# Sharing the sixteen expert rows of a job: VectorE adds six of them instead of four, and the trunk matmuls are dealt out anew behind them

## The chip, the cores and the metric

The kernel runs on one core of one Trainium2 chip. The metric is the device time of one execution in microseconds; the median of three runs of the kernel before is 2108.47 us.

## What is computed

One inference step of a one-layer decoder trunk on 544 tokens (512 of a prompt, 32 of samples), followed by a PEER layer: for each token, eight heads choose 16 of 16384 single-neuron experts each, gather one row of `u` and one row of `v` for each chosen expert, and add `w * v`. All is float32. The part that matters here is the last one:

```python
def _peer_block(xb, w_q, sub_keys, u_tab, v_tab):
    q = (xb @ w_q).reshape(tb, PEER_HEADS, 2, PEER_HALF)
    s = jnp.einsum('thpc,pkc->thpk', q, sub_keys)
    sv, si = lax.top_k(s, PEER_TOPK)
    ...                                   # best 16 of the 16 x 16 sums: experts, gate
    u = u_tab[experts]
    act = jax.nn.gelu(jnp.einsum('thkd,td->thk', u, xb), approximate=False)
    w = gate * act
    return jnp.einsum('thk,thkd->td', w, v_tab[experts])
```

## The kernel before

The first 600 us or so compute the trunk for all tokens as far as the gates, and finish it for the first 256 tokens. Then the row phase begins. It consists of `NJ` = 34 jobs, one for each pair of a tile of 128 tokens and a head (the 32 sample tokens take two jobs). A job has 16 rows, numbered j = 0 to 15; a row is one expert for each of 128 tokens. Counted through, row g is row j = g % 16 of job n = g // 16, so that there are 544 rows. Below, (n, j) names a row by its job and place.

What happens to a row:

- GpSimd (line 628) gathers it: one indirect DMA that brings 128 pieces of 8 KB, the expert's `u` and `v` side by side. The rows lie in a ring of `RING` = 10 slots; gather g waits until row g - 10 has been used up, in strict order (`V_USERS` says by whom, line 625). Ring slots 0 to 3 lie in the tensor called lower, 4 to 9 in upper, so a gather's output tells its slot.
- VectorE (`dot`, line 1789) multiplies its `u` half with the tokens and sums.
- After every fourth dot (`GROUP` = 4), ScalarE takes the gelu of four sums (line 1203), and VectorE multiplies them with the gates (`weigh`, line 1804); this stands behind the dot of the next group's first row.
- The `v` half is then weighed and added, in one of two ways. Either ScalarE scales a 128 x 128 identity by the weights (line 1323) and TensorE multiplies it with the row in two halves of 512 columns into PSUM (line 1037); the sum of a job is added to the tokens once, at j = 10 of the next job (`add_rest`, line 1828). Or VectorE multiplies and adds the row by itself (`add_row`, line 1815), behind the dots with j = 1, 5, 9, 13, for the rows of the group before. `vector_rows(n)` says which rows VectorE takes.

TensorE has more to do beside it: the rest of the trunk for tokens 256 to 543, 678 matmuls. They are dealt out behind the rows: `late_matmuls(j)` of them after row j, in the order of `BANK_JOBS`. These are queries (`Aq`, `As`), then 24 pairs of a gate `g` (8 matmuls, line 958) and a projection `p` (4), then the output projections `w0` to `w7` (8 each), a sum of squares `ssb` (8), transposes (line 968), and queries and scores `q`, `s` (lines 958 and 1013). `PLACE` is the row at which the last matmul of each stands. ScalarE and VectorE do their part of it at fixed rows behind that place: VectorE merges a projection (lines 1839 and 1844) at its place + 8, and normalises all of it at the place of `ssb` + 10 (lines 1856 to 1862). TensorE's `w0` waits for the last merge (semaphore `mergeb_ok`), and `q0.0` for the normalised tokens (`xbTb_ok`). SyncE loads the weights of this work, 512 KB for 8 matmuls of a dense product or 256 KB for the 4 of a projection, into a ring of four, each once the fourth load before it has been used.

In the first `SHARED` = 12 jobs VectorE takes some of the rows; in the others TensorE takes all, but for two of the last job.

Of the kernel before, what the change touches and what calls it, by code (L numbers as in the profile page):

```python
# [126 lines left out]
def vector_rows(n):  # L127

    if n < SHARED:
        return (3, 7, 11, 15)  # L130
    return (13, 15) if n == NJ - 1 else ()


# [3 lines left out]
for _n in range(NJ):  # L137
    for _j in range(TOPK):
        _e = int(_j in vector_rows(_n))
        _counts[_e] += 1  # L140
        V_USERS.append((_e, _counts[_e]))


def group_rows(k):

    return [j for j in range(GROUP * (k % 4), GROUP * (k % 4) + GROUP) if j in vector_rows(k // 4)]
# [10 lines left out]

def late_matmuls(j):

    return 6 if j % 4 == 3 else 2  # L160

# [1 line left out]
for _name, _n in BANK_JOBS:  # L165
    _done += _n
    while _done > _room:
        _at += 1
        _room += late_matmuls(_at % TOPK)
    PLACE[_name] = _at  # L170
# [20 lines left out]
def hybrid_step(nc, a, o):  # L191
    ctx = ExitStack()
    with ctx:
# [440 lines left out]
        def _(pe):  # L634
# [391 lines left out]
            for n in range(NJ):  # L1026
                rows = P if EXPERTS[n][0] < TILES else 32
                mine = [j for j in range(TOPK) if j not in vector_rows(n)]
                if n >= 2:
                    pe.wait_ge(acc_step, ADDED[n - 2])  # L1030
                for j in range(TOPK):
                    if j in mine:
                        g = TOPK * n + j
                        nth = V_USERS[g][1]
                        pe.wait_ge(diag_ok, nth)
                        for h in range(2):
                            mm = pe.matmul(pairs[n % 2][0:rows, h, :], diag[:, (nth - 1) % DIAGS, 0:rows],  # L1037
                                           row(g)[:, D + h * 512:D + (h + 1) * 512],
                                           start=(j == mine[0]), stop=(j == mine[-1]))
                        mm.then_inc(v_used[0], 1)  # L1040
                    for _ in range(late_matmuls(j)):
                        next(late, None)
# [987 lines left out]
```

## Time and profile before

| | |
|---|---|
| median of 3 runs | 2108.47 us (2108.42 to 2109.23) |
| the profiled execution | 2112.58 us |
| its span, first to last instruction | 2110.7 us |
| TensorE, share of the span | 85% |
| VectorE | 72% |
| ScalarE | 24% |
| GpSimd | 33% |
| DMA engines in the row phase | 0.9 or more in nearly every slice |
| mean granted TensorE clock | 0.906 |

The shares are averages over stages of very different kind. In the row phase the two lines on the DMA engines (their busy share and the GB/s that they moved, in 40 slices of 52.8 us each) say more than the shares of the engines: a stage in which the DMA engines never pause takes as long as its bytes take, and a change of the compute engines shows only where the DMA engines pause.

### The profile page before, as it was taken

To read this page: it belongs to the slowest core of one execution; us is meant where nothing else is said; L and a number is where in the kernel's file an instruction comes from. 1 tells how busy PE (TensorE), PEld (TensorE's weight loads), DVE (VectorE), ACT (ScalarE), POOL (GpSimd) and SP (SyncE) were. 2 spreads that over 40 slices of the span, in tenths; PEclk is the share of its full clock that TensorE was granted. 3 is DMA by queue.
4 is the path that set the end of the run, shared out by engine and by line. 5 is a ranking of instruction groups with operands and counts; after the bars stand their busy time and mean duration, and the time that the engine had idled before them with its cause. 6 is when DMAs were issued, how large, how long until landed. Compare 5 with 4: busy or idle time off the path is not lost.

```text
span 2110.7 us, 20878 instructions
## 1 busy us (share of the span) xinstructions
PE 1791.2 (85%) x6300; PEld 1122.1 (53%) x6300; DVE 1526.8 (72%) x3850; ACT 506.8 (24%) x1194; POOL 703.2 (33%) x610
## 2 busy tenths in 40 slices
PE   8997996788898999997978999777787777787876
PEld 7887995788885555554644554333333321333332
DVE  5997763399957777777687767677777767777754
ACT  3111003310022333343122333122222112222111
POOL 1172001000013444443344444444444445444442
PEclk9986657599999999999989999999999989889998
DMA  5334202345659999999899999999999999999996
GB/s 213 100 65 87 80 1 46 93 132 155 195 197 419 418 418 418 417 415 412 347 402 409 420 412 394 417 422 421 421 421 418 414 408 420 406 417 416 413 413 281
DMA packets 112113, 674.12 MB, mean 319 GB/s; under 512 B 12720, under 2 KB 15104, under 8 KB 42000
## 3 DMA queue, kind: packets, MB, share of 16 engines
q0 software_dynamic: 80816, 577.23, 67.3%
q1 hardware_dynamic: 30640, 94.82, 13.4%
q10 hardware_dynamic: 560, 0.92, 0.2%
q8 instruction: 45, 0.74, 0.1%
q14 instruction: 52, 0.43, 0.1%
HBM read 665.79 MB, written 6.21 MB: 318 GB/s over the span
## 4 chain that ended last, share of the span: by engine, by line
PE 39%; DMA 33%; DVE 11%; issue 9%; POOL 5%; ACT 2%; another core or an unknown queue 0%; POOLq 0%; DVEq 0%; ACTq 0%; SPq 0%
DMA upper<-in_peer_uv,upper 20%; PE pair L1037 17%; DMA lower<-in_peer_uv,upper 12%; PE pair L958 4%; PE pair L652 4%; DVE wl L1595 2%; PE pair L917 2%; POOL upper L573 2%; DVE upper L1789 1%; DVE wl L1593 1%; PE pair L734 1%; POOL upper L628 1%; PE pair L849 1%; PE pair L749 1%; POOL lower L628 1%
## 5 line engine op out<-in xcount | busy, mean ns | idle before, releaser
L1037 PE MATMUL pair<-upper 128*128 128x512 f32 (+1 forms) x1184 | 588.9, 641 | 135.5 <-ACT upper L1323 135.5
L628 POOL DMA_INDIRECT upper<-in_peer_uv,upper x324 | 377.1, 1164 | 493.0 <-PE pair L1037 431.4
L1037 PE MATMUL pair<-lower,upper 128*128 128x512 f32 (+1 forms) x792 | 387.2, 631 | 87.1 <-ACT upper L1323 86.4
L1037 PEld LDWEIGHTS pair<-upper 128*128 128x128 f32 (+1 forms) x1184 | 226.9, 198 | 434.1 <-issue 289.4
L628 POOL DMA_INDIRECT lower<-in_peer_uv,upper x220 | 251.6, 1143 | 548.1 <-PE pair L1037 310.6
L1037 PEld LDWEIGHTS pair<-lower,upper 128*128 128x128 f32 (+1 forms) x792 | 150.5, 196 | 283.2 <-issue 194.0
L1789 DVE CUSTOM_DVE_ANT_0 upper<-upper 128x1024 f32<-128x1024 f32 x172 | 210.7, 1225 | 123.0 <-DMA upper<-in_peer_uv,upper 121.0
L1789 DVE CUSTOM_DVE_ANT_0 upper<-upper,lower 128x1024 f32<-128x1024 f32 x152 | 186.0, 1224 | 98.2 <-DMA upper<-in_peer_uv,upper 97.9
L1323 ACT ACTIVATE upper<-upper 128x128 f32<-128x128 f32 (+1 forms) x494 | 164.7, 386 | 304.1 <-DVE upper L1804 301.5
L1789 DVE CUSTOM_DVE_ANT_0 lower<-lower,upper 128x1024 f32<-128x1024 f32 x116 | 142.1, 1225 | 86.6 <-DMA lower<-in_peer_uv,upper 86.5
L958 PE MATMUL pair<-lower 128*128 128x288 f32 x704 | 185.0, 406 | 0.0
L1203 ACT ACTIVATE upper<-upper 128x4 f32<-128x4 f32 x136 | 27.8, 205 | 626.0 <-DVE upper L1789 625.8
L1789 DVE CUSTOM_DVE_ANT_0 lower<-lower 128x1024 f32<-128x1024 f32 x104 | 127.2, 1223 | 69.8 <-DMA lower<-in_peer_uv,upper 69.6
L958 PEld LDWEIGHTS pair<-lower 128*128 128x128 f32 x704 | 133.4, 190 | 65.6 <-issue 37.4
L652 PE MATMUL pair<-lower 128*128 128x272 f32 x576 | 139.7, 407 | 4.1 <-ACT lower L1108 4.1
L652 PEld LDWEIGHTS pair<-lower 128*128 128x128 f32 x576 | 113.8, 198 | 28.8 <-issue 4.3
L1495 DVE SCALAR_TENSOR_TENSOR upper<-upper x120 | 79.7, 741 | 0.0
L958 PE MATMUL pair<-upper,lower 128*128 128x288 f32 x256 | 72.6, 418 | 7.7 <-DVE upper L1844 7.7
L958 PEld LDWEIGHTS pair<-upper,lower 128*128 128x128 f32 x256 | 50.4, 197 | 40.9 <-issue 23.0
L1203 ACT ACT_TABLE_LOAD x56 | 71.8, 1283 | 1.0
L663 PE MATMUL pair<-nTh,whigh 128*128 128x256 f32 x192 | 56.7, 296 | 16.9 <-DVE lower L1658 15.8
L917 PE MATMUL pair<-upper,lower 128*128 128x256 f32 x256 | 59.9, 387 | 4.0 <-ACT lower L1209 2.4
(380 smaller groups left out, 2379.6 us busy)
## 6 DMA issues: line engine op xcount, KB each, us to landing
lower<-in_w_in SPq DMA_DIRECT2D x64, 512.0 KB, 3.6
lower<-in_peer_q SPq DMA_DIRECT2D x32, 512.0 KB
lower<-in_proj SPq DMA_DIRECT2D x48, 256.0 KB, 2.9
lower<-in_w_out SPq DMA_DIRECT2D x16, 512.0 KB, 4.1
upper<-in_peer_uv,upper POOLq DMA_INDIRECT x324
upper<-in_cache_k SPq DMA_DIRECT2D x8, 512.0 KB, 3.8
upper<-in_cache_v SPq DMA_DIRECT2D x8, 512.0 KB, 3.6
lower<-in_peer_uv,upper POOLq DMA_INDIRECT x220
```

The lines of the kernel that those rows point to most:

```text
L573: pool.tensor_tensor(ain[:, j, PAD:ARUN], ain[:, j, PAD:ARUN], sg[:, j % 2, 0:SEQ], ALU.mult)
L628: pool.indirect_dma_start(row(g), None, a["peer_uv"], bass.IndirectOffsetOnAxis(ap=idx[:, n % 8, j:j + 1], axis=0)).then_inc(row_in[g % RI ...
L652: mm = pe.matmul(ps[:, h, 0:HT], w[:, j, :], rhs[:, j, h * HT:(h + 1) * HT], start=(j == 0), stop=(j == k - 1))
L663: mm = pe.matmul(one_bank(ps), wp[:, j * P:(j + 1) * P], xp[:, j, 0:FIRST], start=(j == 0 and n == 0), stop=(j == k - 1 and n == 2))
L917: mm = pe.matmul(ps[:, 0:FIRST], w[:, k, :], xbT[:, k, :], start=(k == 0), stop=(k == KD - 1))
L958: mm = pe.matmul(ps[:, 0:REST], w[:, j, :], x[:, j, :], start=(j == 0), stop=(j == k - 1))
L1037: mm = pe.matmul(pairs[n % 2][0:rows, h, :], diag[:, (nth - 1) % DIAGS, 0:rows], row(g)[:, D + h * 512:D + (h + 1) * 512], start=(j == min ...
L1203: act.activation(gel[:, n % 2, j:j + GROUP], dots[:, n % 2, j:j + GROUP], ACT.Gelu).then_inc(gel_ok, 1)
L1323: act.activation(diag[:, nth % DIAGS, 0:cols], turn, ACT.Copy, scale=weight[:, n % 8, j:j + 1]).then_inc(diag_ok, 1)
L1495: stt(v, src, w, v, ALU.mult, ALU.add).then_inc(conv_step, 1)
L1595: tt(rest, src, rest.bitcast(F32), ALU.subtract).then_inc(split_step, 1)
L1789: dve.tensor_tensor_reduce(u, u, xb(EXPERTS[n][0]), 1.0, 0.0, ALU.mult, ALU.add, dots[:, n % 2, j:j + 1]).then_inc(u_used, 1)
```

## The change

Two functions of the row phase return other numbers. In the first twelve jobs VectorE takes rows 1, 3, 6, 9, 11, 14 instead of 3, 7, 11, 15; TensorE so takes ten instead of twelve. `late_matmuls` gives five matmuls behind these six places and two behind the ten others, 50 for a job, where it gave six behind four places and two behind twelve, 48. It does so in all jobs, also in those in which TensorE takes every row.

```diff
 def vector_rows(n):
 
     if n < SHARED:
-        return (3, 7, 11, 15)
+        return (1, 3, 6, 9, 11, 14)
     return (13, 15) if n == NJ - 1 else ()
...
 def late_matmuls(j):
 
-    return 6 if j % 4 == 3 else 2
+    return 5 if j in (1, 3, 6, 9, 11, 14) else 2
```

All that is worked out from these two moves with them: who frees a slot, the diagonals that ScalarE makes, and `PLACE`. The places, worked out from the two tables:

| last matmul of | before, row | after, row |
|---|---|---|
| p7.2 (the last merged projection) | 117 = (7, 5) | 112 = (7, 0) |
| w0 | 119 = (7, 7) | 115 = (7, 3) |
| ssb | 147 = (9, 3) | 139 = (8, 11) |
| q0.0 | 157 = (9, 13) | 150 = (9, 6) |
| s7.1 (end of the trunk) | 226 = (14, 2) | 217 = (13, 9) |

Three places of the program are shown, each before and after.

On TensorE, around the wait of `w0` for `mergeb_ok` in job 7. L1037 are the two halves of a row, L958 the trunk's matmuls; pair1 collects the rows. Before:

```order
L958 MATMUL pair3<-upper,lower 128x288 [waits bank_free3,late_w_in3]
L958 MATMUL pair3<-upper,lower 128x288
L1037 MATMUL pair1<-upper 128x512 [waits diag_ok]
L1037 MATMUL pair1<-upper 128x512
L958 MATMUL pair3<-upper,lower 128x288 x2
L1037 MATMUL pair1<-upper 128x512 [waits diag_ok]
L1037 MATMUL pair1<-upper 128x512
L958 MATMUL pair2<-upper,lower 128x288 [waits bank_free0,late_w_in0,mergeb_ok]
L958 MATMUL pair2<-upper,lower 128x288 x7
L1037 MATMUL pair1<-lower,upper 128x512 [waits diag_ok]
L1037 MATMUL pair1<-lower,upper 128x512
```

After:

```order
L958 MATMUL pair3<-upper,lower 128x288 [waits bank_free3,late_w_in3]
L958 MATMUL pair3<-upper,lower 128x288
L1037 MATMUL pair1<-lower,upper 128x512 [waits diag_ok,acc_step]
L1037 MATMUL pair1<-lower,upper 128x512
L958 MATMUL pair3<-upper,lower 128x288 x2
L958 MATMUL pair2<-upper,lower 128x288 [waits bank_free0,late_w_in0,mergeb_ok]
L958 MATMUL pair2<-upper,lower 128x288 x4
L1037 MATMUL pair1<-upper 128x512 [waits diag_ok]
L1037 MATMUL pair1<-upper 128x512
```

The row ahead of the wait is (7, 6) before and (7, 0) after; between the wait and the next row, (7, 8) or (7, 2), stand 8 matmuls before and 5 after.

On VectorE, at the merge that ends this wait (L1839 and L1844 with `mergeb_ok`), L1789 being the dots. Before:

```order
L1789 ISA upper<-upper,lower 128x1024 [waits row_in5]
L1789 ISA upper 128x1
L1815 SCALAR_TENSOR_TENSOR upper<-lower,upper 128x1024 [waits acc_step,w_ok]
L1839 TENSOR_TENSOR lower<-lower,pair 128x288 [waits acc_step,bank_full3,bank_free2]
L1844 TENSOR_TENSOR upper<-upper,lower 128x288 [waits bank_free3,mergeb_ok]
```

After:

```order
L1789 ISA lower,upper<-lower 128x1024 [waits row_in0]
L1789 ISA upper 128x1
L1804 TENSOR_TENSOR upper<-upper 128x4 [waits gate_ok,gel_ok]
L1760 TENSOR_SCALAR upper<-upper 128x16 [waits dve_step]
L1761 TENSOR_SCALAR upper<-upper 128x16
L1762 TENSOR_SCALAR upper<-upper 128x16
L1765 CAST upper<-upper 128x32 [waits dve_step]
L1839 TENSOR_TENSOR lower<-lower,pair 128x288 [waits bank_full3,bank_free2]
L1844 TENSOR_TENSOR upper<-upper,lower 128x288 [waits bank_free3,mergeb_ok]
```

The merge stood behind the dot of row 125 = (7, 13) and one added row; now it stands behind the dot of row 120 = (7, 8) with no added row.

On VectorE, at the normalisation for which `q0.0` waits (L1856 and what follows). Before:

```order
L1789 ISA upper<-upper,lower 128x1024 [waits row_in7]
L1789 ISA upper 128x1
L1815 SCALAR_TENSOR_TENSOR upper<-upper 128x1024 [waits acc_step,w_ok]
L1856 RECIPROCAL upper<-upper 128x288 [waits acc_step,h2rb_ok]
L1858 SCALAR_TENSOR_TENSOR lower<-upper 128x288 [waits dve_step]
```

After:

```order
L1789 ISA upper<-upper,lower 128x1024 [waits row_in9]
L1789 ISA upper 128x1
L1815 SCALAR_TENSOR_TENSOR upper<-upper 128x1024 [waits acc_step,w_ok] x2
L1737 TENSOR_TENSOR upper<-upper 128x256 [waits acc_step]
L1741 CAST upper<-upper 128x32 [waits dve_step]
L1745 MAX upper<-upper 128x8 [waits dve_step]
L1856 RECIPROCAL upper<-upper 128x288 [waits h2rb_ok]
L1858 SCALAR_TENSOR_TENSOR lower<-upper 128x288 [waits dve_step]
```

It stood behind row 157 = (9, 13) and one added row, and now stands behind row 149 = (9, 5) and two.

## Rows read from the trace of the kernel before

**Rows 1.** The page: span, DMA share and GB/s by slice of 52.8 us, gather queue
```profile
span 2110.7 us, 20878 instructions
...
DMA  5334202345659999999899999999999999999996
GB/s 213 100 65 87 80 1 46 93 132 155 195 197 419 418 418 418 417 415 412 347 402 409 420 412 394 417 422 421 421 421 418 414 408 420 406 417 416 413 413 281
...
q0 software_dynamic: 80816, 577.23, 67.3%
```

**Rows 2.** Busy time by stretch: us, engines busy (instructions), TensorE clock, DMA share, GB/s
```profile
748.00:796.00 48.00, 44.33 (x144) 26.84 (x143) 36.37 (x89) 18.61 (x31) 20.31 (x16) 1.00 1.02 418
...
1300.00:2050.00 750.00, 583.99 (x1196) 229.09 (x1195) 539.94 (x1420) 177.27 (x471) 323.58 (x295) 0.92 1.01 417
```

**Rows 3.** Dots, one group, 748 to 796 us: busy, mean ns, idle before
```profile
L1789 DVE CUSTOM_DVE_ANT_0 upper<-upper,lower 128x1024 f32<-128x1024 f32 x11 | 13.5, 1224 | 8.0 <-DMA upper<-in_peer_uv,upper 8.0
```

**Rows 4.** Busy time by stretch, where the DMA rate falls (columns as in Rows 2)
```profile
985.00:1015.00 30.00, 22.25 (x58) 12.78 (x57) 21.77 (x45) 5.96 (x13) 7.10 (x6) 0.83 0.74 293
...
1080.00:1120.00 40.00, 34.26 (x111) 19.07 (x110) 37.88 (x93) 11.04 (x26) 19.12 (x16) 0.95 0.98 386
...
1250.00:1300.00 50.00, 48.99 (x160) 27.90 (x159) 33.23 (x89) 16.61 (x51) 23.54 (x19) 1.00 0.98 383
```

**Rows 5.** The same in steps of 5 us, at the deepest fall
```profile
1000.00:1005.00 5.00, 3.56 (x8) 2.56 (x9) 3.50 (x7) 0.00 (x0) 0.00 (x0) 0.50 0.63 264
1005.00:1010.00 5.00, 5.00 (x18) 3.32 (x17) 2.23 (x7) 1.06 (x4) 0.00 (x0) 0.93 0.19 69
```

**Rows 6.** Gathers issued around that fall: start, duration, instruction [idle before, releaser]
```profile
995.74 1.61 POOL L628 DMA_INDIRECT upper<-in_peer_uv,upper  x1 [0.31 <-issue]
1010.19 1.59 POOL L628 DMA_INDIRECT lower<-in_peer_uv,upper  x1 [12.85 <-PE pair L1037]
```

**Rows 7.** Timeline of TensorE and VectorE there (columns as in Rows 6)
```profile
991.81 1.88 PE L1037 MATMUL pair<-upper 128*128 128x512 f32 x4
...
997.78 1.23 DVE L1789 CUSTOM_DVE_ANT_0 upper<-upper,lower 128x1024 f32<-128x1024 f32 x1 [0.44 <-DMA upper<-in_peer_uv,upper]
...
998.93 1.28 DVE L1815 SCALAR_TENSOR_TENSOR upper<-lower,upper 128x1024 f32<-128x1024 f32 x1
...
1000.92 0.46 DVE L1844 TENSOR_TENSOR upper<-upper,lower 128x288 f32<-128x288 f32 x1
...
1001.44 6.23 PE L958 MATMUL pair<-upper,lower 128*128 128x288 f32 x16 [7.75 <-DVE upper L1844]
...
1007.50 1.88 PE L1037 MATMUL pair<-lower,upper 128*128 128x512 f32 x4
```

**Rows 8.** Timeline of VectorE at the normalisation
```profile
1097.21 1.28 DVE L1815 SCALAR_TENSOR_TENSOR upper<-upper 128x1024 f32<-128x1024 f32 x1
1098.64 1.95 DVE L1856 RECIPROCAL upper<-upper 128x288 f32<-128x288 f32 x1 [0.15 <-DVE upper L1815]
...
1105.34 0.37 DVE L1862 COPY lower<-lower 128x192 f32<-128x192 f32 x1
```

**Rows 9.** Gathers issued around the normalisation
```profile
1094.81 1.44 POOL L628 DMA_INDIRECT lower<-in_peer_uv,upper  x1 [0.30 <-issue]
1102.53 1.09 POOL L628 DMA_INDIRECT lower<-in_peer_uv,upper  x1 [6.28 <-PE pair L1037]
```

**Rows 10.** The chain that ended last, 1150 to 1320 us: start, duration, what
```profile
1208.79 1.96 PE pair L1037 x4
1210.75 0.97 PE pair L958 x4
1211.72 1.72 PE pair L1037 x4
...
1290.10 1.73 PE pair L1037 x4
```

**Rows 11.** All gathers into upper: shortest, median, longest ns, first and last start
```profile
L628 POOL DMA_INDIRECT upper<-in_peer_uv,upper x324: 939/947/2234, 618.8 to 2073.1; - x162
```

## The prediction

> **What bounds the kernel now.** I read the page's two DMA lines first, since the row phase gathers 577 MB [rows 1]. From slice 13 on they stand at 0.9 or more and near 418 GB/s, with one digit 8 in the row of nines (347 GB/s) and a 6 in the last slice, where the work runs out. Then I cut that phase into stretches: from 748 to 796 us the DMA engines are busy for the whole time at 418 GB/s, while TensorE is busy for 44.3 and VectorE for 36.4 of 48 us [rows 2]. The sizes say the same. A row is 577.23 MB / 544 = 1.06 MB, 2.54 us at 418 GB/s; sixteen take 40.6 us, and the weights for 48 trunk matmuls (six loads of 512 KB) 7.5 us more: 48.1 us for a job. The dots wait for their rows (8.0 us before eleven dots [rows 3]). After 1300 us it is 417 GB/s for 750 us [rows 2]. So the row phase takes as long as its bytes, plus the time in which the DMA engines starve, and the change leaves the bytes as they are. What it can win or lose is in the pauses. Length times (418 - rate) / 418 gives them [rows 4]: 985 to 1015 us 30 x 125/418 = 9.0 us; 1080 to 1120 us 40 x 32/418 = 3.1 us; 1250 to 1300 us 50 x 35/418 = 4.2 us. Together 16.3 us, 0.8% of the span. That is all that could be won, and each has a cause of its own.
>
> **The steady jobs.** VectorE gets two rows more in each of 12 jobs: 24 x 1.28 us [rows 8] = 30.7 us, 2.6 us in a job, with the semaphore gap behind each about 2.8: 36.4 becomes 39.2 of 48 us. TensorE loses two rows of 1.72 us and gets two trunk matmuls of 0.97 / 2 = 0.49 us [rows 10]: 12 x 1.72 + 48 x 0.49 = 43.9 becomes 10 x 1.72 + 50 x 0.49 = 41.4 us. Both stay below 48.1 us, so that I cost this at **0**; the gathers cover it. Were that cover gone and VectorE the bound, it would be up to 30.7 us.
>
> The places also lose their even step. Before, the matmuls repeat every four rows and a projection's bank is drained three rows before TensorE wants it again; by the tables of the change, the margin is now 0 to 3 rows, and in jobs 5 to 7 four times -1 row. One row is 3.0 us, and TensorE takes some 10 us for the rows and matmuls of a group, so it arrives at about the same time as the drain. A wait there falls into the 48.1 - 41.4 = 6.7 us that it has to spare in a job: **0**, at worst some of 4 x 3 us, which the ring would have to show as a pause.
>
> **The wait of w0 (985 to 1015 us).** TensorE ends row (7, 6) at 993.7 us and then stands until VectorE's last merge, at 1001.4 us [rows 7]. VectorE does that merge behind the dot of row 125, although its inputs are ready earlier. While TensorE stands, it frees no slots: gather 129 goes out at 995.74 us, gather 130 at 1010.19 us, 14.45 us apart [rows 6], and the DMA engines fall to 264 and 69 GB/s [rows 5]. From the merge to gather 130 it is 8.8 us: eight matmuls (6.1 us, since the granted clock is 0.50 after the stand [rows 5]), the row (1.9), the issue (0.8).
>
> After, the merge stands behind row 120, w0 behind row 112. I count from the dot of row 117. The last gather before the pause is 123; it needs row 113, which VectorE adds behind dot 117: at +3.0 us (1.2 + 1.3 + issue). Three more rows at 3.0 us bring dot 120 to +9.0; dot, weighing, the small ones and two merges (3.0 us) bring the end of the merge to +12.0. Then five matmuls at half clock (4.9), the row (1.9), the issue (0.8): gather 124 at +19.6. The gap is 16.6 us, 2.1 us longer than before. TensorE stands longer (from row 112 to 120 are eight rows, before seven), but has three matmuls fewer behind it. In favour of the new order: with gather 123, nearly six rows are unlanded, with 129 five, worth up to 2.5 us. Against it: the longer stand can keep the clock down for the row too (1.4 us more), and VectorE has the adds of two rows behind dot 117. I take **+2** (-1 to +5), by the gap.
>
> **The normalisation (1080 to 1120 us).** Here VectorE is the bound, busy for 37.9 of 40 us [rows 4], with one burst from 1098.6 to 1105.7 us in which it takes no dot [rows 8]. The 7.7 us between gathers 161 and 162 [rows 9] come from TensorE: the transposes that wait for ScalarE stand ahead of row (9, 8). Afterwards they stand behind row (9, 0), so the first gathers can come 2 to 3 us earlier; but the burst is preceded by two added rows and three small operations of the routing, and ends 1.3 to 2.6 us later, and so does the next group's weighing. **+0.5** (-3.1, all of the pause, to +2.6, two added rows uncovered).
>
> **The end of the trunk (1250 to 1300 us).** From row (12, 0) on TensorE takes all rows. The chain runs on it alone from 1208.8 to 1291.8 us, 83.0 us for rows 192 to 220 [rows 10]. 29 rows x 1.72 = 49.9 us, the rest, 33.1 us, are the 678 - 576 = 102 matmuls of the trunk then left. After, 678 - 600 = 78 are left, 25.3 us by the same price, 7.8 us fewer, more than the pause of 4.2 us. But they stand closer (50 a job, + 0.97 us), so until row 217 TensorE is as much the bound as before, for 26 rows instead of 35. **-2.5** (-4.2 to 0): in the middle, since I can't tell how much of the pause arises late.
>
> **The gathers' issue.** An issue takes 0.947 us in the median and up to 2.23 us [rows 11], and the long ones are beside VectorE's work. So 24 more long VectorE operations can lengthen more of them. The rows run four to five gathers ahead, which hides one microsecond: 0. The Trainium skill ("SBUF — State Buffer", "Who interferes with whom") states that a VectorE instruction with two SBUF inputs contends with a GpSimd instruction that reads SBUF, and that the second blocks fully. The added rows are of that kind, and so are the dots; by that rule the rows' spread is a lock, and more of it comes.
>
> The sum against the profiled execution (2112.6 us, span 2110.7): 0 + 2 + 0.5 - 2.5 + 0 = 0.0 us. That run lies 4.1 us above the median of three, so the change goes onto the median: 2108.47 + 0 = **2108.5 us**. The ends of the terms, added, give -8.3 and +7.6 us.
>
> **The rivals.**
> - *No change that can be measured* (0.57): the terms cancel or are small, 2104.3 to 2112.7 us. It includes that the change doesn't do what it says because another thing sets the pace. For it: 418 GB/s whatever TensorE's load (44 of 48 us, or 584 of 750 us later).
> - *Slower, by the stand at w0* (0.23). Where the ring is empty, each microsecond of the gap counts in full. If the gap grows to 19 us and VectorE's burst is uncovered, it is + 4.5 + 2.5 = 7 us: **2115.5 us**. It decides from a gap above about 18 us. For it: one more row of waiting, VectorE is 95% busy near there. Against it: two gathers (124 and 125) can go out together at its end.
> - *Faster, by the trunk's end* (0.17). The 7.8 us that TensorE is spared end the pause of 4.2 us fully, and the earlier gathers at the normalisation take 2 us of the 3.1: - 6 us, **2102.5 us**. It decides when the stretch before row 217 shows 418 GB/s and w0 costs no more than before.
> - *The gathers' issue comes onto the path* (0.03): if each of the 24 added rows delayed one gather by its 1.28 us with nothing to hide it, +30.7 us: 2139 us. Against it: dots already do this 544 times, at 418 GB/s. That is the mechanism to which the skill's rule on the shared port (the same section) would lead, if the queue ever ran without stock.
>
> **How the numbers follow.** The likeliest case gives 2108.5 us. The range takes in the faster rival and the slower one: 2102 to 2116 us, leaving out some 1 in 10. A change of 0.2%, 4.2 us, is about what a measurement can tell from none. Faster: 0.17 from its rival and 0.01 from the edge of the first; slower: 0.23 + 0.03; the rest is the same: 0.18, 0.56, 0.26.
>
> **What the profile after would show.** 418 GB/s from 700 us to the w0 wait; VectorE near 39 and TensorE near 41.5 of 48 us in a steady job. At w0 a gap of 16 to 17 us between two gathers, the first behind it into a slot of upper, with another at once behind it, and about 11 us lost. At the normalisation about 3 us lost, at the trunk's end (some 25 us earlier in rows) 1 to 2 us. From 1300 us on nothing new. I would be wrong if the steady jobs fell below 418 GB/s (VectorE or the issue of gathers on the path), if the order of the merge moved the pause by a whole row more than reckoned, or if a new pause appeared where the margin is -1 row (jobs 5 to 7).

## The result and the profile after

In one series of 20 alternated runs of each kernel the median is 2115.59 us after (2111.59 to 2120.74) and 2110.56 us before (2107.38 to 2116.14). The ratio is 1.0022, with a 95% interval of 1.0013 to 1.0030: the change costs about 5 us, 0.2%. The time lies within the predicted range of 2102 to 2116 us, but it is not the likeliest case, no change: it lies just beyond the 0.2% bound, on the slower side. That it falls on the figure of the slower rival, 2115.5 us, is luck: the kernel before is 2.1 us slower in this series than in the three runs that the prediction started from, and the mechanism is another, as shown below.

The page of the profiled execution (2116.8 us), lines as in [rows 1]:

```profile
span 2114.9 us, 20729 instructions
...
DMA  5334202344659999998989999999999999999996
GB/s 213 98 73 79 80 1 46 100 132 152 199 207 419 418 418 418 411 414 342 419 359 421 419 383 414 421 421 416 421 416 414 410 418 417 413 419 412 420 412 287
...
L628 POOL DMA_INDIRECT upper<-in_peer_uv,upper x324 | 364.4, 1125 | 501.6 <-PE pair L1037 443.6
```

Two digits 8 stand now in the row of nines. The falls have moved forward in time, so they are compared by stage and not by slice. At w0 the rate is 342 GB/s (slice 19), where it was 347 (slice 20). At the normalisation it is 359 (slice 21), where it was 402 and 409 (slices 21 and 22). At the end of the trunk it is 383 (slice 24), where it was 394 (slice 25). Slice 17 has 411 where it had 417. No other slice of the row phase fell by as much as these. The busy time by stretch (us, then PE, PEld, DVE, ACT, POOL with their counts, granted clock, DMA share, GB/s) says the same of the stretches of [rows 2, 4]:

```profile
748.00:796.00 48.00, 43.36 (x140) 26.81 (x139) 37.96 (x89) 15.47 (x27) 19.26 (x16) 0.96 1.02 418
...
985.00:1015.00 30.00, 27.23 (x86) 17.64 (x87) 20.75 (x41) 2.87 (x9) 8.72 (x8) 0.89 0.69 280
1080.00:1120.00 40.00, 29.93 (x100) 16.63 (x98) 35.71 (x83) 10.34 (x26) 16.74 (x15) 0.87 0.85 341
1250.00:1300.00 50.00, 45.16 (x136) 23.51 (x134) 33.55 (x94) 14.19 (x46) 22.41 (x20) 1.00 0.94 375
1300.00:2050.00 750.00, 583.40 (x1184) 228.27 (x1184) 541.04 (x1422) 176.78 (x465) 325.00 (x297) 0.92 1.01 416
```

In a steady job the 418 GB/s stand as before, with VectorE at 38.0 and TensorE at 43.4 of 48 us. The 750 us behind the trunk's end give 416 GB/s against 417; a whole GB/s there would be 1.8 us, so most of the added time is in the pauses.

The pauses move a few us from kernel to kernel, so for the comparisons below I cut four wider stretches, the same for all kernels: 870 to 930 us (jobs 5 to 7), 975 to 1020 (w0), 1060 to 1125 (normalisation), 1240 to 1305 (end of the trunk), and count length x (419 - rate) / 419 in each. First before, then after, in that order:

```profile
870.00:930.00 60.00, 55.43 (x180) 33.56 (x179) 45.07 (x109) 24.46 (x41) 25.40 (x20) 1.00 1.02 417
975.00:1020.00 45.00, 35.21 (x103) 21.27 (x102) 31.21 (x75) 8.51 (x19) 13.83 (x12) 0.89 0.83 332
1060.00:1125.00 65.00, 52.49 (x150) 27.49 (x149) 57.68 (x143) 20.01 (x48) 27.02 (x23) 0.89 0.99 400
1240.00:1305.00 65.00, 63.99 (x216) 36.84 (x215) 44.13 (x121) 22.35 (x69) 30.69 (x24) 1.00 0.99 391
```

```profile
870.00:930.00 60.00, 53.07 (x173) 32.72 (x172) 47.30 (x113) 23.59 (x38) 25.39 (x20) 0.97 1.01 409
975.00:1020.00 45.00, 34.58 (x112) 22.02 (x111) 32.85 (x69) 8.46 (x20) 13.56 (x12) 0.89 0.80 327
1060.00:1125.00 65.00, 43.45 (x139) 23.97 (x138) 54.88 (x131) 16.64 (x41) 25.66 (x23) 0.87 0.91 371
1240.00:1305.00 65.00, 57.72 (x175) 30.62 (x174) 42.43 (x115) 19.51 (x62) 27.62 (x25) 0.98 0.96 385
```

That is 0.3 + 9.3 + 2.9 + 4.3 = 16.8 us before and 1.4 + 9.9 + 7.4 + 5.3 = 24.0 us after (last digits from the rounded rates): +7.2 us, of which +4.5 at the normalisation, +1.1 in jobs 5 to 7, +1.0 at the trunk's end and +0.6 at w0. The two spans differ by 4.2 us and the medians by 5.0; the four stretches don't contain all that differs between two single executions, so a sum of them is good to some 2 or 3 us.

A single stretch can be judged better, because several kernels of the experiments below are the same as the changed one up to some place and so repeat it. In five traces with the code of the changed kernel, jobs 5 to 7 lose 1.4, 0.9, 0.3, 0.4 and 0.3 us, and w0 9.9, 9.8, 10.8, 10.0 and 10.1 us. At the normalisation two such traces lose 7.4 and 6.8 us, at the trunk's end four traces with the changed kernel's dealing and rows lose 5.3, 5.6, 5.0 and 5.3 us, where four with those of the kernel before lose 4.3, 3.9, 4.2 and 3.6 us. So one trace of a stretch is good to about 1 us: the +4.5 at the normalisation and the +1.0 at the trunk's end are differences, while the +1.1 in jobs 5 to 7 and the +0.6 at w0 can't be told from the spread.

**At w0.** TensorE and VectorE, then the gathers that belong to it (start, duration, instruction, idle before and releaser, as in [rows 6, 7]):

```profile
979.23 1.20 POOL L628 DMA_INDIRECT lower<-in_peer_uv,upper  x1 [0.30 <-issue]
...
987.26 0.46 DVE L1844 TENSOR_TENSOR upper<-upper,lower 128x288 f32<-128x288 f32 x1
...
987.77 4.57 PE L958 MATMUL pair<-upper,lower 128*128 128x288 f32 x10 [10.43 <-DVE upper L1844]
...
992.17 1.88 PE L1037 MATMUL pair<-upper 128*128 128x512 f32 x4
...
994.87 1.26 POOL L628 DMA_INDIRECT upper<-in_peer_uv,upper  x1 [14.43 <-PE pair L1037]
...
996.43 0.94 POOL L628 DMA_INDIRECT upper<-in_peer_uv,upper  x1 [0.30 <-issue]
```

TensorE stands for 10.43 us (before 7.75), five matmuls (ten records in the trace) and a row follow the merge, and the gathers stand still for 994.87 - 979.23 = 15.64 us (before 14.45). Two go out together at the end.

**At the normalisation.** VectorE and TensorE, and the two gathers on either side of the gap:

```profile
1074.88 0.16 DVE L1804 TENSOR_TENSOR upper<-upper 128x4 f32<-128x4 f32 x1
...
1077.36 1.28 DVE L1815 SCALAR_TENSOR_TENSOR upper<-upper 128x1024 f32<-128x1024 f32 x1
...
1078.87 1.28 DVE L1815 SCALAR_TENSOR_TENSOR upper<-upper 128x1024 f32<-128x1024 f32 x1 [0.22 <-DVE upper L1815]
...
1081.09 1.93 DVE L1856 RECIPROCAL upper<-upper 128x288 f32<-128x288 f32 x1
...
1087.97 0.26 DVE L1862 COPY lower<-lower 128x192 f32<-128x192 f32 x1
...
1093.29 0.16 DVE L1804 TENSOR_TENSOR upper<-upper 128x4 f32<-128x4 f32 x1
...
1093.93 3.69 PE L1037 MATMUL pair<-upper 128*128 128x512 f32 x4 [4.32 <-ACT upper L1323]
```

```profile
1084.71 1.01 POOL L628 DMA_INDIRECT upper<-in_peer_uv,upper  x1 [0.30 <-issue]
1098.44 0.95 POOL L628 DMA_INDIRECT upper<-in_peer_uv,upper  x1 [12.72 <-PE pair L1037]
```

The weighings on either side of the burst in the kernel before:

```profile
1095.35 0.16 DVE L1804 TENSOR_TENSOR upper<-upper 128x4 f32<-128x4 f32 x1
...
1109.06 0.15 DVE L1804 TENSOR_TENSOR upper<-upper 128x4 f32<-128x4 f32 x1
```

"The burst" is VectorE's work from line 1856 to line 1862, in which it takes no dot. Two adds stand ahead of it. It ends at 1088.2 us, 13.4 us behind the weighing that precedes it (before 1105.7 - 1095.35 = 10.4), and the next weighing, which TensorE needs for its next row, comes 18.4 us behind the first one (before 1109.06 - 1095.35 = 13.7). Then TensorE's first row takes 3.69 us, where the row at that point took 1.98 us before. The gathers stand still for 13.7 us; before, the longest gap here was 7.7 us [rows 9].

### The profile page after: what moved, and what is told of

The parts are those of the page before. It is cut to its first block, busy times and chain, and to the rows that moved or that the text cites. A ratio compares the mean times of both kernels' runs of the same rounds, so it can differ in the third digit from the quotient of the medians.

```text
span 2114.9 us, 20729 instructions
## 1 busy us (share of the span) xinstructions
PE 1755.3 (83%) x6204; PEld 1106.0 (52%) x6204; DVE 1554.6 (74%) x3874; ACT 493.9 (23%) x1166; POOL 691.4 (33%) x610
## 4 chain that ended last, share of the span: by engine, by line
PE 35%; DMA 34%; DVE 14%; issue 9%; POOL 5%; ACT 2%; another core or an unknown queue 0%; DVEq 0%; POOLq 0%; ACTq 0%; SPq 0%
DMA upper<-in_peer_uv,upper 18%; PE pair L1037 14%; DMA lower<-in_peer_uv,upper 14%; PE pair L958 5%; PE pair L652 4%; DVE wl L1595 2%; DVE upper L1789 2%; POOL upper L573 2%; POOL upper L628 2%; DVE wl L1593 1%; PE pair L734 1%; PE pair L849 1%; POOL lower L628 1%; DVE lower L1789 1%; PE pair L749 1%
## 5 line engine op out<-in xcount | busy, mean ns | idle before, releaser
L1037 PE MATMUL pair<-upper 128*128 128x512 f32 (+1 forms) x1124 | 556.4, 640 | 151.4 <-ACT upper L1323 150.5
L628 POOL DMA_INDIRECT upper<-in_peer_uv,upper x324 | 364.4, 1125 | 501.6 <-PE pair L1037 443.6
L1037 PE MATMUL pair<-lower,upper 128*128 128x512 f32 (+1 forms) x756 | 378.4, 645 | 108.8 <-ACT upper L1323 108.8
L1037 PEld LDWEIGHTS pair<-upper 128*128 128x128 f32 (+1 forms) x1124 | 214.1, 197 | 442.8 <-issue 286.4
L628 POOL DMA_INDIRECT lower<-in_peer_uv,upper x220 | 253.0, 1150 | 556.5 <-PE pair L1037 305.4
L1037 PEld LDWEIGHTS pair<-lower,upper 128*128 128x128 f32 (+1 forms) x756 | 146.1, 199 | 306.2 <-issue 199.9
L1789 DVE CUSTOM_DVE_ANT_0 upper<-upper 128x1024 f32<-128x1024 f32 x172 | 210.7, 1225 | 122.6 <-DMA upper<-in_peer_uv,upper 120.6
L1789 DVE CUSTOM_DVE_ANT_0 upper<-upper,lower 128x1024 f32<-128x1024 f32 x152 | 185.6, 1223 | 86.6 <-DMA upper<-in_peer_uv,upper 85.3
L1323 ACT ACTIVATE upper<-upper 128x128 f32<-128x128 f32 (+1 forms) x470 | 156.9, 386 | 304.4 <-DVE upper L1804 304.2
L1789 DVE CUSTOM_DVE_ANT_0 lower<-lower,upper 128x1024 f32<-128x1024 f32 x116 | 142.2, 1225 | 88.2 <-DMA lower<-in_peer_uv,upper 85.0
L958 PE MATMUL pair<-lower 128*128 128x288 f32 x704 | 188.5, 409 | 5.2 <-DVE lower L1862 5.2
L958 PEld LDWEIGHTS pair<-lower 128*128 128x128 f32 x704 | 135.2, 193 | 73.4 <-issue 39.1
L1789 DVE CUSTOM_DVE_ANT_0 lower<-lower 128x1024 f32<-128x1024 f32 x104 | 127.1, 1223 | 54.5 <-DMA lower<-in_peer_uv,upper 52.8
L958 PE MATMUL pair<-upper,lower 128*128 128x288 f32 x256 | 70.6, 416 | 10.4 <-DVE upper L1844 10.4
L663 PE MATMUL pair<-nTh,whigh 128*128 128x256 f32 x192 | 58.2, 303 | 16.7 <-DVE lower L1658 15.6
L958 PEld LDWEIGHTS pair<-upper,lower 128*128 128x128 f32 x256 | 50.1, 196 | 34.8 <-issue 12.5
```

Of the source, the lines that this page charges most:

```text
L628: pool.indirect_dma_start(row(g), None, a["peer_uv"], bass.IndirectOffsetOnAxis(ap=idx[:, n % 8, j:j + 1], axis=0)).then_inc(row_in[g % RI ...
L663: mm = pe.matmul(one_bank(ps), wp[:, j * P:(j + 1) * P], xp[:, j, 0:FIRST], start=(j == 0 and n == 0), stop=(j == k - 1 and n == 2))
L958: mm = pe.matmul(ps[:, 0:REST], w[:, j, :], x[:, j, :], start=(j == 0), stop=(j == k - 1))
L1323: act.activation(diag[:, nth % DIAGS, 0:cols], turn, ACT.Copy, scale=weight[:, n % 8, j:j + 1]).then_inc(diag_ok, 1)
L1789: dve.tensor_tensor_reduce(u, u, xb(EXPERTS[n][0]), 1.0, 0.0, ALU.mult, ALU.add, dots[:, n % 2, j:j + 1]).then_inc(u_used, 1)
```

## The experiments

Each diff below is against the kernel named in its sentence. "Pauses" are always the four stretches in the order given above. Kernels of one series ran on one chip beside the kernel before, and a ratio is to the kernel before of the same series; the changed kernel itself ran only in the series of the result. Times are compared within a series, and across series only by their ratios.

### First series: which half of the change, and is it the merge?

**Rows alone** (against before):

```diff
-        return (3, 7, 11, 15)
+        return (1, 3, 6, 9, 11, 14)
```

> VectorE takes rows 1, 3, 6, 9, 11, 14 in the first twelve jobs, as in the change; the trunk matmuls are dealt as before (6 or 2), so that all places, and with them the row at which each merge and the normalisation stand, are those of before. Theory A (the pauses): what the change costs sits at places, above all at the normalisation, where it lost 7.4 us instead of 3.1, and there it is both the second added row and the routing that stands beside it. Here the normalisation is again behind row 157, where no routing is near, but has two added rows ahead: I expect 4 to 5 us lost there, 9 to 10 at w0, 4 at the trunk's end, nothing at 880 to 910 us; together +1 to +2 us against before. Rival B (load): VectorE's 30.7 us more of work are what costs, wherever it stands; then this kernel alone is +5 us. Rival C (dealing): 0 us.

**The dealing alone** (against before):

```diff
-    return 6 if j % 4 == 3 else 2
+    return 5 if j in (1, 3, 6, 9, 11, 14) else 2
```

> Only the dealing of the trunk matmuls is changed (5 behind rows 1, 3, 6, 9, 11, 14 and 2 behind the others); VectorE takes rows 3, 7, 11, 15 as before. Theory A (the pauses): the places are those of the change, the normalisation stands behind row 149 beside the routing, with one added row; I expect 5 to 6 us lost there, 10 at w0, 5 at the trunk's end, together +3 us against before. Rival B (VectorE's load): 0 us. Rival C (dealing alone): +5 us.

**The last merge three rows earlier**, on the kernel before and on the changed one:

```diff
-                        yield PLACE[f"p{q}.{b}"] + 8
+                        yield PLACE[f"p{q}.{b}"] + (5 if (q, b) == (KD - 1, 2) else 8)
```

> The kernel before, but VectorE's last merge (projection p7.2) stands 5 rows behind its place instead of 8: behind the dot of row 122 instead of 125. Theory A: at w0 TensorE stands because that merge is fixed to a late row, although its inputs are ready by about row 122; three rows of 3 us earlier take the stand from 7.7 us to 1 or 2 and the pause of 9.0 us to 1 to 3: -6 to -8 us, about 2103 us beside 2110. Rival: the merge waits for TensorE and ScalarE where it stands now, VectorE's dots are held up in turn and the pause only moves: 0 to -3 us.

> The changed kernel with the same edit: the last merge behind row 117 instead of 120. Theory A: the stand of 10.4 us becomes 2, the gap of 15.6 us between gathers 123 and 124 becomes 7, and the loss of 9.9 us becomes 1 to 3: -7 us against the changed kernel, -2 against before. Rival: as above, 0 to -3 us against the changed kernel.

| kernel | median (runs), us | ratio, 95% | pauses, us | sum |
|---|---|---|---|---|
| before, this series | 2108.97 (21) | | 0.3, 9.3, 2.9, 4.3 | 16.8 |
| rows alone | 2115.81 (9) | 1.0027, 1.0015 to 1.0040 | 1.6, 12.8, 5.3, 4.8 | 24.5 |
| dealing alone | 2116.42 (7) | 1.0028, 1.0016 to 1.0039 | 0.1, 10.2, 7.1, 5.9 | 23.3 |
| before, merge earlier | 2101.89 (5) | 0.9963, 0.9950 to 0.9977 | 0.1, 1.2, 5.7, 3.9 | 10.9 |
| after, merge earlier | 2111.30 (11) | 1.0009, 1.0000 to 1.0018 | 0.7, 3.1, 9.3, 5.6 | 18.7 |

(The pauses of the kernel before are those of its trace above.)

Each half alone costs as much as both together; the halves don't add. Both expectations missed: the rows alone were to cost 1 to 2 us and cost 6.8 by the medians, the dealing alone 3 us and cost 7.4. Each of them looks like the rival that puts all of the change's 5 us on this half, and both rivals can't hold. With the rows alone it is w0 that is worse. The last gather ahead of its gap and the first behind it:

```profile
990.88 0.94 POOL L628 DMA_INDIRECT upper<-in_peer_uv,upper  x1 [0.30 <-issue]
1009.60 0.95 POOL L628 DMA_INDIRECT upper<-in_peer_uv,upper  x1 [17.77 <-PE pair L1037]
```

18.7 us instead of 14.45. The merge is still at row 125, where two of VectorE's adds stand ahead of it instead of one. TensorE stands for 13.50 us instead of 7.75, in part because row (7, 6), the last one ahead of the wait before, is now VectorE's, and its first row afterwards takes 3.62 us instead of 1.88. In the changed kernel, with the merge at row 120, the gap is 15.6 us. With the dealing alone the normalisation loses 7.1 us, as in the changed kernel, though VectorE has only one add a group.

The earlier merge confirms what the stand of TensorE at w0 costs. In the kernel before:

```profile
985.00:1015.00 30.00, 29.58 (x92) 17.72 (x91) 23.17 (x52) 3.96 (x10) 11.25 (x10) 0.96 1.00 403
```

The pause of 9.3 us is gone but for 1.2, and the kernel is 7 us faster than before, as expected. One part was not foreseen: the normalisation, 90 us later, now loses 5.7 us instead of 2.9:

```profile
1060.00:1125.00 65.00, 50.49 (x153) 26.91 (x152) 56.02 (x144) 21.54 (x49) 29.63 (x24) 0.89 0.97 382
```

On the changed kernel the same edit takes the pause at w0 from 9.9 to 3.1 us and puts 1.9 us on the normalisation. It was expected at 2 us below before and is 2.3 us above it by the medians.

### Second series: what makes the normalisation and the trunk's end longer?

**The normalisation moved back** behind row (9, 13), where no routing stands beside it (against after):

```diff
-... [("gap0", 15), ("ssb", KD)]
+... [("gap0", 38), ("ssb", KD)]
...
-                for _ in range(15):
+                for _ in range(38):
```

> The changed kernel with 38 empty places instead of 15 ahead of the sum of squares, so that the normalisation stands behind row 157 = (9, 13) as in the kernel before, with two added rows ahead but no step of the routing beside it, instead of behind row 149 = (9, 5); the trunk ends eight rows later. Theory A1 (it is the place in the job): the pause at the normalisation falls from 7.6 us to the 5.4 us of the kernel with only the rows changed, -2 us in all. Theory A2 (it is the load of the two added rows): 7.6 us stay, 0 us.

**The burst cut in four**, two blocks behind each of four dots, with TensorE's `q0.0` waiting for them one by one (on after; and on before together with the earlier merge):

```diff
-                pe.wait_ge(xbTb_ok, KD)
-                for b in range(2):
-                    yield from dense_query(0, b)
+                yield from dense("q0.0", xbT_b[:, :, 0:REST], KD, xbTb_ok)
+                yield from dense_query(0, 1)
...
                 for k in range(KD):
+                    if k and k % 2 == 0:
+                        yield PLACE["ssb"] + 10 + k // 2
```

> The changed kernel, with VectorE's normalisation (7 us without a dot) cut in four: two of the eight pieces behind each of the rows 149 to 152, and the first matmuls of q0.0 each waiting for their own piece only. Theory A: VectorE's work is the same, but dots 150 to 152 are done in between, so the gap of 13.7 us between gathers 157 and 158 shrinks only if the group's weighing comes earlier, which it does not as long as all of the work stands ahead of it; what is left is that less stands ahead of it (three quarters): 2 us less pause, 5 to 6 us instead of 7.6. If the pause were made by the long stand without a dot as such, it would go down to 2 us or less.

> The kernel before with the last merge 5 rows behind its place, as in the run before_merge5, and the normalisation cut in four behind rows 157 to 160. Theory A: the merge gives -7 us (measured), the pauses of 1060 to 1120 us in that run were 5.6 us, of which the cut takes 2: about 2100 us, 9 us below before. If the cut gives nothing: 2102 us.

**The old dealing from job 12 on** (against after):

```diff
+    j = g % TOPK
+    if g >= TOPK * SHARED:
+        return 6 if j % 4 == 3 else 2
     return 5 if j in (1, 3, 6, 9, 11, 14) else 2
```

> The changed kernel, but from job 12 on the trunk matmuls are dealt as before (6 or 2, 48 a job). Theory A: the pause at the trunk's end is that of a TensorE with all rows and 50 matmuls a job; with 48 a job it falls from 5.5 us to about 4.4 us, -1 us in all, within the noise of the times but to be seen in the DMA rate. Rival: 24 matmuls fewer left over should have shortened it already, and the old dealing makes it longer again by running for more rows: +1 us.

| kernel | median (runs), us | ratio, 95% | pauses, us | sum |
|---|---|---|---|---|
| before, this series | 2107.77 (20) | | | |
| normalisation moved back | 2115.80 (6) | 1.0039, 1.0026 to 1.0053 | 0.9, 9.8, 6.7, 7.8 | 25.2 |
| burst cut | 2114.80 (6) | 1.0033, 1.0020 to 1.0046 | 0.3, 10.8, 7.0, 5.0 | 23.1 |
| old dealing at the end | 2112.12 (9) | 1.0022, 1.0011 to 1.0032 | 0.4, 10.0, 6.8, 2.8 | 20.0 |
| before, merge earlier and burst cut | 2102.50 (12) | 0.9974, 0.9965 to 0.9984 | 0.4, 0.2, 5.0, 4.2 | 9.8 |

Neither the place of the normalisation nor its standing in one piece is by itself the cause: 6.7 and 7.0 us, where the changed kernel loses 7.4 and, in the trace of the old dealing at the end, which is the same up to here, 6.8. The theory that only the place in the job counts, by which the first edit was to win 2 us, is refuted; for the cut 5 to 6 us had been expected. Moved back, the stop comes later, but it comes:

```profile
1103.83 0.96 POOL L628 DMA_INDIRECT upper<-in_peer_uv,upper  x1 [0.30 <-issue]
1115.27 2.02 POOL L628 DMA_INDIRECT upper<-in_peer_uv,upper  x1 [10.48 <-PE pair L1037]
```

It also moves the rest of the trunk nearer to its end, which then loses 7.8 us. With the burst cut, three quarters of it still stand ahead of the weighing that TensorE waits for and one quarter behind it (the weighing is at 1089.06 us, the burst ends at 1090.94); the gap between gathers is 14.5 us (1079.78 to 1094.30). On the kernel before, the cut gives nothing beyond the earlier merge (0.9974 against 0.9963 in the first series, intervals that overlap).

The old dealing in the last jobs halves the pause at the trunk's end:

```profile
1240.00:1305.00 65.00, 59.65 (x181) 30.93 (x179) 45.53 (x127) 20.99 (x63) 30.45 (x27) 1.00 0.99 401
```

401 GB/s where the changed kernel had 385, 2.5 us, for 1 us expected. The median is 2.7 and 3.7 us below the other two changed kernels of the series, though the intervals of the ratios overlap.

### Third series: VectorE's load at the normalisation, and TensorE's at the trunk's end

**Two added rows instead of six in jobs 8 and 9** (on after; and on before, where it was four, with the earlier merge):

```diff
 def vector_rows(n):
 
+    if n in (8, 9):
+        return (7, 15)
     if n < SHARED:
```

> The changed kernel, but in jobs 8 and 9 VectorE takes two rows (7 and 15) instead of six; places as changed. Theory B' (local load): the pause at the normalisation (7.6 us) is what VectorE cannot do in time between the w0 wait and the normalisation, so that eight added rows fewer there (10 us of VectorE) take it to 1 to 3 us: -5 us against the changed kernel, about 2110. Rival A1 (only the place beside the routing counts, as the kernel with four rows and the new dealing still lost 7.3 us): 6 to 7 us stay.

> The kernel before with the last merge 5 rows behind its place, and two rows (7 and 15) instead of four for VectorE in jobs 8 and 9. Theory B': the pauses between 1060 and 1120 us, 5.6 us in the run before_merge5, fall to 1 to 3 us: 2099 us beside 2102 of that run. If TensorE, with two rows more in these jobs, becomes late instead, nothing is won: 2102 us or more.

**VectorE adds rows in two more jobs**, 12 and 13, on the kernel before with the earlier merge, without and with the edit above:

```diff
-SHARED = 12
+SHARED = 14
```

> The kernel before with the last merge 5 rows behind its place, and VectorE taking rows 3, 7, 11, 15 in jobs 12 and 13 too. The pause at the trunk's end (3.8 us in the run before_merge5) comes from a TensorE that has every row and the trunk; with four rows fewer in each of the two jobs (6.9 us each) it should go to 0 to 1 us: 2099 us. Rival: VectorE's load takes its place, no gain.

> All three together: last merge 5 rows behind its place, two rows for VectorE in jobs 8 and 9, four in jobs 12 and 13. If the pauses add up as places of their own, 3 us less in each of two: 2096 us; the sum of the time lost to pauses until 1320 us should be under 5 us, beside 17 in the kernel before.

| kernel | median (runs), us | ratio, 95% | pauses, us | sum |
|---|---|---|---|---|
| before, this series | 2110.23 (19) | | | |
| after, light | 2111.96 (11) | 1.0013, 1.0004 to 1.0022 | 0.3, 10.1, 3.7, 5.3 | 19.4 |
| before, merge and light | 2103.16 (6) | 0.9968, 0.9956 to 0.9980 | 0.1, 0.1, 6.5, 3.6 | 10.3 |
| before, merge and SHARED 14 | 2102.65 (8) | 0.9969, 0.9957 to 0.9981 | 0.3, 0.9, 5.7, 0.5 | 7.4 |
| before, all three | 2100.40 (5) | 0.9961, 0.9948 to 0.9975 | 0.3, 0.8, 5.7, 0.5 | 7.3 |

With four rows less for VectorE in each of jobs 8 and 9 the pause at the normalisation falls from 7.4 (or 6.8) to 3.7 us, for 1 to 3 expected; w0, ahead of the edit, and the trunk's end stay at 10.1 and 5.3 us. So VectorE's added rows there are a cause. But they are not the two rows of the change in particular: under the new dealing, six rows lose 7.4 us, four lose 7.1 (the dealing alone) and two lose 3.7. The edit also gives these rows to TensorE, which no run separates. Its gap between gathers (lines are two higher in this kernel):

```profile
1086.90 1.53 POOL L630 DMA_INDIRECT upper<-in_peer_uv,upper  x1 [0.99 <-PE pair L1039]
1096.52 1.01 POOL L630 DMA_INDIRECT upper<-in_peer_uv,upper  x1 [8.09 <-PE pair L1039]
```

9.6 us against 13.7. On the kernel before, which has four rows there, the edit gives nothing (6.5 against 5.7 us, for 1 to 3 expected): there the pause is not VectorE's adds, and what makes it 5.7 us after the earlier merge stays open.

The time from the weighing ahead of the burst to the one behind it can be read in every trace, and set beside the pause:

| kernel | rows of VectorE in job 9 | normalisation behind | weighing to weighing, us | pause, us |
|---|---|---|---|---|
| before | 4 | (9, 13) | 13.7 | 2.9 |
| before, merge earlier | 4 | (9, 13) | 14.7 | 5.7 |
| before, merge and light | 2 | (9, 13) | 12.7 | 6.5 |
| rows alone | 6 | (9, 13) | 15.4 | 5.3 |
| normalisation moved back | 6 | (9, 13) | 15.1 | 6.7 |
| after, light | 2 | (9, 5) | 15.3 | 3.7 |
| dealing alone | 4 | (9, 5) | 17.1 | 7.1 |
| after, burst cut | 6 | (9, 5), in four | 17.0 | 7.0 |
| after | 6 | (9, 5) | 18.4 | 7.4 |

The time between the weighings follows what is queued on VectorE: the place beside the routing is worth 3.3 or 3.4 us (18.4 against 15.1, 17.1 against 13.7), the second added row 1.3 or 1.7 us. The pause doesn't follow it alone: 3.7 us at 15.3, and 6.7 at 15.1. What else sizes the pause wasn't found.

With `SHARED` = 14 the pause at the trunk's end is gone, as expected:

```profile
1240.00:1305.00 65.00, 58.00 (x183) 31.90 (x181) 53.65 (x135) 19.93 (x60) 29.27 (x26) 0.97 1.01 416
```

TensorE is busy for 58.0 of 65 us (63.99 before), VectorE for 53.7 (44.1), and 3.4 us of pause less than with the earlier merge alone. The median, expected at 2099 us, doesn't show it: 0.9969 stands against 0.9963 of the first series. A gain of up to 2 us may be hidden in the interval; that it comes to the whole 3.4 us is unlikely. Where it went wasn't found.

The best kernels beat both: the earlier merge alone takes 7 us from the kernel before (0.9963) and all three edits 10 us (0.9961), for 2096 us and pauses under 5 us expected; the two can't be told apart, and the one-line edit is enough.

## Why the prediction came out as it did

**The frame held.** "What it can win or lose is in the pauses": the steady jobs are at 418 GB/s with six added rows, and so is the phase after 1300 us within 1 GB/s. VectorE was put at 39.2 of 48 us and is at 38.0; TensorE was put at 41.4 and reads 43.4; the granted clock is 0.96 in that stretch, where it was 1.00.

**w0 (predicted +2, between -1 and +5): +0.6 us.** The mechanism was right line by line: a gap of 15.6 us for 16.6 predicted, 7.15 us from the merge's end to the gather for 7.6, gathers 124 and 125 together. The gap grew by 1.2 us and the pause by 0.6, which the spread of 9.8 to 10.8 us in five traces of this code would hide; two gathers go out together at its end, but no run tests what that is worth. One reading was wrong: "VectorE is 95% busy near there" is the row of the normalisation (37.88 of 40 us), 80 us later; at w0 it is 21.77 of 30 us, 73% [rows 4]. The rival that was to decide from a gap of 18 us is seen in the kernel with the rows alone: gap 18.7 us, pause 12.8.

**The normalisation (predicted +0.5, at most +2.6): +4.5 us. This is the step that failed.** Both halves of the sentence were right in direction. The four gathers of the group come at 5.3, 6.5, 8.3 and 9.8 us behind the weighing, where it was 7.2, 9.1, 11.1 and 12.6: "2 to 3 us earlier". The burst ends 3.0 us later, for 1.3 to 2.6 predicted. But I let the next weighing move by the same amount, and it moved by 18.4 - 13.7 = 4.7 us. Between the burst and that weighing stand three dots, and at the new place the steps of the routing (lines 1748 to 1757) stand between them: from the burst's end to the weighing 5.1 us, before 3.4. And I held the row behind it at its usual length, where it takes 3.69 us (1.98 before). So the bound of +2.6 counted two added rows only; it left out what else is queued on VectorE up to the operation that TensorE waits for. The gain on the early gathers also seems to have counted for nothing: the same ten slots are used up earlier, and what they are ahead can then be waited out; no run separates this. What is shown is that each part of the change makes this pause longer (the dealing alone 7.1 us, the rows alone 5.3, together 7.4) and that fewer rows of VectorE at that place make it shorter (3.7). That the routing's steps at the new place are what costs is not: moved away from them, the time between the weighings falls to 15.1 us and the pause is still 6.7. The account above explains the 18.4 us; the size of the pause stays in part open.

**The trunk's end (predicted -2.5, between -4.2 and 0): +1.0 us, the wrong sign.** "7.8 us fewer, more than the pause of 4.2" set the work that TensorE is spared against the pause, as if it didn't matter where in the stage that work goes. What counts is where in the stage the gathers run dry. TensorE is busy without a break over the whole pause in both kernels, and the pause begins only when SyncE has issued the last load of trunk weights. Before, then after: that issue, the row that TensorE works on behind or at it, and the first of four rows with no matmul between them (the 678 places of the trunk hold 30 at which no matmul stands, `gap0` and `gap1`; these are those of `gap1`):

```profile
1243.13 0.33 SPq L529 DMA_DIRECT2D lower<-in_peer_q  x1
...
1244.05 1.88 PE L1037 MATMUL pair<-upper 128*128 128x512 f32 x4
...
1289.94 7.03 PE L1037 MATMUL pair<-lower,upper 128*128 128x512 f32 x16
```

```profile
1222.28 0.33 SPq L529 DMA_DIRECT2D lower<-in_peer_q  x1
...
1222.09 1.88 PE L1037 MATMUL pair<-upper 128*128 128x512 f32 x4
...
1269.09 7.03 PE L1037 MATMUL pair<-lower,upper 128*128 128x512 f32 x16
```

But for that load, only rows are moved from there on, 2.54 us each. Between these marks lie 16 rows in both kernels: 40.6 us of bytes, for which TensorE takes 45.9 us before and 47.0 us after, 5.3 and 6.4 us more. So this estimate says +1.1 us, where the pause grew by 1.0. The rows that the trunk no longer covers were taken off at the other end of the stage, where weights are still loaded and nothing is lost (420 GB/s from 1180 to 1240 us in the kernel before). It is an account after the fact and not a full one: with the old dealing from job 12 on, the excess is again 5.3 us and the pause only 2.8. That TensorE's load in these jobs is the cause is shown: the old dealing there takes 2.5 us off, and giving rows to VectorE takes the pause to 0.5 us.

**Jobs 5 to 7 (predicted 0, at worst a few us): +1.1 us in one trace, not shown to be more than 0.** The prediction named a new pause here as a sign against it. But four other traces with the same code up to here lose 0.9, 0.3, 0.4 and 0.3 us, where the kernel before loses 0.3. The dealing alone, which has the margins of -1 row, loses 0.1 us and the rows alone 1.6, so that nothing points at the margins. Where the changed kernel's trace does lose, a row of TensorE takes 3.44 us behind a stand of 2.15 in which it waits for ScalarE's diagonal:

```profile
888.82 3.44 PE L1037 MATMUL pair<-upper 128*128 128x512 f32 x4 [2.15 <-ACT upper L1323]
```

**The gathers' issue (predicted 0): 0.** With 24 more long VectorE operations the mean of the issues into upper fell from 1164 to 1125 ns. The Trainium skill ("SBUF — State Buffer", "Who interferes with whom") states that a VectorE instruction with two SBUF inputs contends with a GpSimd instruction that reads SBUF. Some issues here last up to 2.2 us, but more such instructions didn't make the mean longer (issues into lower 1143 before, 1150 ns after). Whether a single long issue costs time at a pause wasn't tested.

**The sum.** 0 + 0.6 + 4.5 + 1.0 + 1.1 = 7.2 us against a predicted 0.0; in the medians 5 us. The case that came is the slower one in sign, but not by its mechanism: I had given the slower side to w0, where little was lost, and the loss came at the normalisation, above its bound of +2.6 us. Two errors, 4.0 us at the normalisation and 3.5 us at the trunk's end, have the same sign; that the total still fell into the range is owed to the width of the range.

## What to carry to other kernels

Where a ring feeds a DMA-bound phase, the change of a division of work is worth what it does at the few places where the queue runs dry; at such a place, count every operation on the engine's queue up to the one that is waited for, at its new neighbours, not only the added ones. When work is dealt out more densely, compare load and bytes over those rows in which the queue runs dry, not the work saved in all. And a pause removed may come back in part at the next tight place: here 2.8 of 8.1 us did.

## What the runs showed that I had not expected

- The two halves of the change cost 0.27% and 0.28% alone and 0.22% together. At w0 the rows alone add 3.4 us to the pause and both together 0.6; at the normalisation the dealing alone adds 4.2 and both 4.5.
- TensorE's first row after a stand can take 3.4 to 3.8 us against 1.9: in the changed kernel 3.44 and 3.69 us behind stands of 2.15 and 4.32 us, in the kernel before 3.75 us behind one of 3.70 us (at 1074.95 us). Not every stand does it: at 961.83 us a row behind 2.37 us takes 1.98 us. The granted clock in the 5 us around the two of the changed kernel is below full speed, and within them it is 0.50, the lower level of 1.2 GHz, from 890 to 892 us and from 1094 to 1096 us:

```profile
890.00:895.00 5.00, 5.00 (x11) 2.38 (x10) 4.78 (x11) 2.43 (x4) 1.75 (x1) 0.74 0.98 403
1095.00:1100.00 5.00, 5.00 (x12) 2.48 (x11) 4.78 (x10) 0.42 (x2) 0.95 (x1) 0.76 0.00 2
```

- The second of these two stretches also shows how fully the DMA engines can stop in a phase that is bound by them: 2 GB/s for 5 us, with TensorE and VectorE both busy for nearly the whole time.
- A gather can go out late with no releaser that the trace names, as here, where GpSimd is idle for 4.76 us ("issue"):

```profile
950.04 1.88 POOL L628 DMA_INDIRECT lower<-in_peer_uv,upper  x1 [4.76 <-issue]
```

  What it waits for was not looked into.
